# Attention with values as 64-column weights, two heads per output bank, and probabilities normalised before the transpose

### What is the reference?

```python
# each of the three, per head; bias/mask where there is one
s = einsum("qd,kd->qk", q, k) * scale + bias
p = softmax(s, axis=-1)                 # over the keys
o = einsum("qk,kd->qd", p, v)           # 512 queries x 64
# sparse (first block):  16 heads, one shared key/value head, causal, 128..512 keys, top-128 mask
# latent (second block):  8 heads, 4 blocks of 128 queries with 768 keys, 2 with 256 keys
# odd layer (second block): 8 neighbourhood heads (768 keys, the first 512 with a bias),
#                           then 8 grouped-query heads (768 keys, no bias)
```

### What was edited?

The value product changes sides: the values of 128 keys (128x64) become the weights and the transposed probabilities (128 queries) move, so the output is features x tokens at once. The two heads of a pair write partitions 0 to 63 and 64 to 127 of the same bank, their products alternating by key block; items are ordered with the two heads of a block next to each other. Dividing by the sum can no longer be done on the output, whose partitions are now features, so VectorE multiplies the probabilities themselves (128 x keys) by the reciprocal before they are transposed. In VectorE's program this stands, for item i-1, ahead of the maximum of item i. The output transposes and the 128x64 scalings go; a copy (and in the sparse stage a VectorE subtraction for the low half, which replaces two GpSimd passes) takes each finished bank. Buffers of transposed probabilities go from 2 to 4, query buffers from 2 to 4.

```diff
-                self.items = [(p, hh, b) for p in range(npairs) for hh in range(2) for b in range(nqb)]
+                self.items = [(p, hh, b) for p in range(npairs) for b in range(nqb) for hh in range(2)]
...
-                for i in range(n + 5):
-                    p = (i - 4) // (2 * self.nqb) - 1 if i >= 5 and (i - 4) % (2 * self.nqb) == 0 else None
-                    yield i, i if i < n else None, i - 2 if 2 <= i <= n + 1 else None, i - 3 if 3 <= i <= n + 2 else None, p
+                for i in range(n + 4):
+                    pair = (i - 4) // 2 if i >= 4 and i % 2 == 0 and i - 4 < n else None
...
+                    yield i, i if i < n else None, i - 1 if 1 <= i <= n else None, i - 2 if 2 <= i <= n + 1 else None, pair, done
...  TensorE
-                        e.wait_ge(*st.at("exp", t))
+                        e.wait_ge(*st.at("p_scaled", t))
...
-                        for j in range(nt):
-                            e.mm(self.obanks[w % 2][:, 0:64], self.PT[w % 2][:, col(j)], self.V(h, b, j), j == 0,
-                                 j == nt - 1).then_inc(*P.up(("value", w)))
...
+                        for j in range(nt):
+                            for hh in range(2):
+                                e.mm(self.obanks[k % 2][par(hh), at:at + 128], self.V(2 * p + hh, b, j),
+                                     self.PT[(2 * pair + hh) % 4][:, col(j)], j == 0, j == nt - 1).then_inc(*P.up(("value", pair)))
...  VectorE
+                    if x is not None:
+                        p, hh, b = self.items[x]
+                        nk, masked = self.nkeys(b), self.mask(2 * p + hh, b)
+                        mx, m2, s1, s2, rc = self.scratch(x)
+                        v.wait_ge(*st.at("exp", x))
+                        if masked is not None and masked[0] < nk:
+                            v.tt(s1, s1, s2, ALU.add).then_inc(*D.up())
+                            v.wait_ge(*D.now())
+                        v.rec(rc, s1).then_inc(*D.up())
+                        v.wait_ge(*D.now())
+                        pb = self.SB_[x % 3]
+                        v.ts(pb[:, 0:nk], pb[:, 0:nk], rc, None, ALU.mult).then_inc(*D.up(("p_scaled", x)))
                     if self.parts and s is not None and s % self.nqb == 2:
-                        self.parts.dve(v, D, s // self.nqb + 1)
+                        self.parts.dve(v, D, s // self.nqb + 2)
                     if s is not None:
...                     (the maximum of item s, unchanged)
+                    if done is not None and self.rest:
...
+                        v.tt(self.rest(p)[:, b0 * 128:b0 * 128 + n], self.obanks[done % 2][:, 0:n],
+                             self.out(p)[:, b0 * 128:b0 * 128 + n], ALU.subtract).then_inc(*D.up(("attended", done)))
...
-                    if w is not None:
...
-                        v.wait_ge(*st.at("value", w))
...
-                        v.ts(self.OV[p % 2][:, at:at + 64], self.obanks[w % 2][:, 0:64], rc, None, ALU.mult).then_inc(
-                            *D.up(("value_read", w)))
```

More of the change, by code:

```diff
@@ L432, in program @@
         MOD2 = alloc(192)
-        SMALL = alloc(700)
+        SMALL = alloc(380)
         spos = [0]
@@ L438, in small @@
             spos[0] += n
-            assert spos[0] <= 700
+            assert spos[0] <= 380
             return a
@@ L1162, in act @@
                         e.wait_ge(*w)
-                    if h >= 2:
-                        e.wait_ge(*self.st.at("score", self.nqb * (h - 1) - 1))
+                    if h >= 4:
+                        e.wait_ge(*self.st.at("score", 2 * self.nqb * (h // 2 - 1) - 1))
                     e.act(self.slots(h)[0][1][y, :], self.queries(h)[y, :], ACT.Copy).then_inc(*A.up(("q_hi", h)))
@@ L1178, in program, with __init__ @@
         class Attention:
-            def __init__(self, st, npairs, nqb, passes, V, nkeys, mask, out, q_ready, u0=0, parts=None, out_free=lambda p: []):
-                self.out_free = out_free
+            def __init__(self, st, npairs, nqb, passes, V, nkeys, mask, out, q_ready, u0=0, parts=None, rest=None):
                 self.st, self.npairs, self.nqb, self.passes, self.V, self.parts = st, npairs, nqb, passes, V, parts
-                self.nkeys, self.mask, self.out, self.q_ready = nkeys, mask, out, q_ready
+                self.nkeys, self.mask, self.out, self.q_ready, self.rest = nkeys, mask, out, q_ready, rest
                 self.u0 = u0
-                self.items = [(p, hh, b) for p in range(npairs) for hh in range(2) for b in range(nqb)]
+                self.items = [(p, hh, b) for p in range(npairs) for b in range(nqb) for hh in range(2)]
+                self.chunks = [(p, b0, min(nqb, b0 + 4)) for p in range(npairs) for b0 in range(0, nqb, 4)]
                 widest = max(nkeys(b) for b in range(nqb))
                 self.score_banks = [PSB[:, 0:1024], PSB[:, 1024:2048]] if widest > 512 else banks[0:4]
-                self.SB_, self.PT, self.ST_ = tiles(3, widest), tiles(2, widest), tiles(6, 8)
-                self.OV = tiles(2, 128 * nqb)
+                self.SB_, self.PT, self.ST_ = tiles(3, widest), tiles(4, widest), tiles(6, 8)
                 self.tbanks, self.obanks = banks[4:6], banks[6:8]
@@ L1196, in steps, with chunk_of @@
                 n = len(self.items)
-                for i in range(n + 5):
-                    p = (i - 4) // (2 * self.nqb) - 1 if i >= 5 and (i - 4) % (2 * self.nqb) == 0 else None
-                    yield i, i if i < n else None, i - 2 if 2 <= i <= n + 1 else None, i - 3 if 3 <= i <= n + 2 else None, p
+                for i in range(n + 4):
+                    pair = (i - 4) // 2 if i >= 4 and i % 2 == 0 and i - 4 < n else None
+                    done = None
+                    if i >= 5 and i % 2:
+                        p, _, b = self.items[i - 5]
+                        done = next((k for k, (cp, _, end) in enumerate(self.chunks) if cp == p and end == b + 1), None)
+                    yield i, i if i < n else None, i - 1 if 1 <= i <= n else None, i - 2 if 2 <= i <= n + 1 else None, pair, done
+            def chunk_of(self, p, b):
+                return next(k for k, (cp, b0, end) in enumerate(self.chunks) if cp == p and b0 <= b < end)
             def scratch(self, i):
@@ L1207, in pe @@
                 u = self.u0
-                for i, s, t, w, p_out in self.steps():
+                for i, s, _, t, pair, _ in self.steps():
                     if hook:
@@ L1234, in pe @@
                             u += 1
-                    if w is not None:
[L1236 to L1240, removed]
-                        for j in range(nt):
-                            e.mm(self.obanks[w % 2][:, 0:64], self.PT[w % 2][:, col(j)], self.V(h, b, j), j == 0,
-                                 j == nt - 1).then_inc(*P.up(("value", w)))
[L1244 to L1252, removed]
+                    if pair is not None:
+                        p, _, b = self.items[2 * pair]
+                        k, nt = self.chunk_of(p, b), self.nkeys(b) // 128
+                        if k >= 2:
+                            e.wait_ge(*st.at("attended", k - 2))
+                        for hh in range(2):
+                            e.wait_ge(*st.at("p_T", 2 * pair + hh))
+                        at = (b - self.chunks[k][1]) * 128
+                        for j in range(nt):
+                            for hh in range(2):
+                                e.mm(self.obanks[k % 2][par(hh), at:at + 128], self.V(2 * p + hh, b, j),
+                                     self.PT[(2 * pair + hh) % 4][:, col(j)], j == 0, j == nt - 1).then_inc(*P.up(("value", pair)))
             def act(self, e, hook=None):
@@ L1256, in act @@
                 u = self.u0
-                for i, s, t, w, p_out in self.steps():
+                for i, s, _, t, _, done in self.steps():
                     if hook:
                         u = hook(i, u)
+                    if done is not None:
+                        p, b0, end = self.chunks[done]
+                        n = (end - b0) * 128
+                        e.wait_ge(*st.at("value", (p * self.nqb + end) - 1))
+                        ahead = [] if self.rest else [("attended", done)]
+                        e.act(self.out(p)[:, b0 * 128:b0 * 128 + n], self.obanks[done % 2][:, 0:n], ACT.Copy).then_inc(
+                            *A.up(("out_hi", done), *ahead))
                     if t is not None:
@@ L1264, in act @@
                             e.wait_ge(*st.at("transposed", u))
-                            if t >= 2:
-                                e.wait_ge(*st.at("value", t - 2))
-                            e.act(self.PT[t % 2][:, lo:lo + n], self.tbanks[u % 2][:, 0:n], ACT.Copy).then_inc(*A.up(("tbank", u), ("p_T", t)))
+                            if t >= 4:
+                                e.wait_ge(*st.at("value", t // 2 - 2))
```

(72 more changed lines are left out.)

### Where does the old version spend its time?

One profiled execution on the slowest core, in us unless ns is written; L12 is line 12 of the kernel. 1 busy time (PEld: TensorE's weight loads), 2 busy tenths in 40 slices (PEclk: granted clock), 3 DMA queues, 4 the chain that ended last, 5 costly groups with the idle time before them and its releaser, 6 DMA issues.

```text
span 3623.9 us, 41293 instructions
## 1 busy us (share of the span) xinstructions
PE 3432.4 (95%) x16636; PEld 2600.9 (72%) x16636; DVE 1610.4 (44%) x3108; ACT 1239.9 (34%) x2276; POOL 1059.0 (29%) x910
## 2 busy tenths in 40 slices
PE   7999999889899999989899998999998999999998
PEld 3346888558788865647788856888886559948886
DVE  7744446486566676223455514112124117421223
ACT  2413233357332235035433314211114217633222
POOL 0233444462344410021255402222322021014443
PEclk9999999999999999989899999999999999999999
DMA  7424555110355541100011121111111111012222
GB/s 295 184 91 160 202 202 208 70 47 3 149 198 197 197 170 47 47 25 10 24 46 38 27 81 47 47 70 70 51 66 53 70 44 45 1 47 93 93 100 86
DMA packets 67614, 335.43 MB, mean 93 GB/s; under 512 B 32416, under 2 KB 35424, under 8 KB 42592
## 3 DMA queue, kind: packets, MB, share of 16 engines
q1 hardware_dynamic: 66560, 330.56, 24.8%
q10 hardware_dynamic: 864, 2.24, 0.2%
HBM read 325.86 MB, written 6.91 MB: 92 GB/s over the span
## 4 chain that ended last, share of the span: by engine, by line
PE 78%; DVE 9%; ACT 5%; DMA 3%; POOL 2%; issue 2%; SPq 1%; POOLq 0%; DVEq 0%; ACTq 0%
PE PSB L556 15%; PE PSB L648 14%; PE PSB L652 14%; PE PSB L649 14%; PE PSB L1242 4%; PE PSB L1223 3%; PE PSB L1232 2%; PE PSB L2962 1%; DVE SB L389 1%; DMA SB<-in_ada 1%; PE PSB L1791 1%; PE PSB L2403 1%; DVE SB L1635 1%; POOL SB L2715 1%; DVE SB L1633 1%
## 5 line engine op out<-in xcount | busy, mean ns | idle before, releaser
L652 PE MATMUL PSB<-R,WSR 128*128 128x512 f32 x2556 | 871.9, 371 | 0.0
L556 PE MATMUL PSB<-SB 128*128 128x512 f32 x1760 | 654.8, 534 | 11.7 <-ACT SB L1452 9.2
L622 POOL TENSOR_TENSOR WSR<-SB,ahead 128x1024 fp32r<-128x1024 f32 x164 | 392.9, 2397 | 674.1 <-ACT ahead L591 674.1
L556 PEld LDWEIGHTS PSB<-SB 128*128 128x128 f32 x1760 | 338.6, 193 | 325.2 <-issue 298.9
L648 PE MATMUL PSB<-R,ahead 128*128 128x512 f32 x1528 | 561.9, 368 | 0.0
L649 PE MATMUL PSB<-R,ahead 128*128 128x512 f32 x1528 | 546.0, 367 | 0.0
L652 PEld LDWEIGHTS PSB<-R,WSR 128*128 128x128 f32 x2556 | 449.5, 189 | 64.1
L622 POOL TENSOR_TENSOR WSR<-SB,ffn_weights 128x1024 fp32r<-128x1024 f32 x96 | 230.1, 2397 | 391.1 <-ACT ffn_weights L591 391.1
L648 PEld LDWEIGHTS PSB<-R,ahead 128*128 128x128 f32 x1528 | 286.9, 188 | 63.0
L648 PE MATMUL PSB<-R,ffn_weights 128*128 128x512 f32 x868 | 324.5, 374 | 7.2 <-POOL WSR L622 7.2
L649 PEld LDWEIGHTS PSB<-R,ahead 128*128 128x128 f32 x1528 | 286.9, 188 | 48.3
(11 more groups left out here) (368 smaller groups left out, 4887.2 us busy)
## 6 DMA issues: line engine op xcount, KB each, us to landing
SB<-in_w SPq DMA_DIRECT2D x95, 2048.0 KB, 8.0
SB<-in_ada SPq DMA_DIRECT2D x96, 1024.0 KB, 5.1
SB<-gate_rows SPq DMA_DIRECT2D x12, 512.0 KB, 4.0
SB<-in_rpb SPq DMA_DIRECT2D x8, 448.0 KB, 4.2
spill<-SB SPq DMA_DIRECT2D x1, 3072.0 KB, 9.7
SB<-gate_rows SPq DMA_DIRECT2D x24, 128.0 KB, 3.8
SB<-spill SPq DMA_DIRECT2D x1, 3072.0 KB, 10.0
SB<-in_x SPq DMA_DIRECT2D x8, 256.0 KB, 6.5
```

Of the source, the lines that this page charges most:

```text
L556: ins = e.mm(banks[ring[(g + c) % len(ring)]][0:m, 0:n], t[:, 0:m], xs[k][:, lo:lo + n], k == 0, k == nkt - 1)
L622: e.tt(lr, t, hf, ALU.subtract).then_inc(*G.up(("lo", j)))
L652: ins = e.mm(b[:, 0:n], wl, xh[:, lo:lo + n], False, last)
```

### How fast was the old version?

| what | value |
|---|---|
| time, median of 3 runs | 3624.48 us (3619.25 to 3625.34) |
| span of the profiled execution | 3623.9 us (its own time outside the profile is not given) |
| TensorE busy | 3432.4 us, 95% of the span |
| VectorE / ScalarE / GpSimd busy | 1610.4 / 1239.9 / 1059.0 us |
| L1242 value products, all three stages | 192.9 us busy, 1,536 records for 768 products |
| L1250 turning the outputs back | 13.8 us busy, 88 transposes |
| L1341 reciprocal of a sum | 0.15 us each |
| L1327 + L1330 maximum with mask, neighbourhood heads | 0.751 + 0.083 + 0.154 us, after a maximum of the 256 others (L1322) of 0.421 us |
| L1284 + L1286 exponentials, neighbourhood heads | 0.722 us and 0.459 us, each with a 0.19 us read of its sum |
| L1327, L1284 sparse stage, mean over 128, 256, 384 and 512 keys | 0.486 us and 0.559 us |
| L1173, L1174, L1176 query parts, per neighbourhood / grouped-query / sparse head | 0.64 + 0.94 / 0.69 / 0.89 us on VectorE |

### Faster or slower?

Change in run time: +2.3%.

The changed kernel takes 3705.72 us (median of 4 runs, 3702.27 to 3712.24) against 3621.86 us before (median of 4 runs): slower, ratio 1.0228, 95% interval 1.0215 to 1.0242. The prediction was 3703 us. The profiled execution has a span of 3710.4 us; before it was 3623.9 us.

The account below looks back on a forecast made before the run. TensorE was taken to bound latent and grouped-query items before, a VectorE-ScalarE loop after the change. Sparse +47, neighbourhood +38, grouped-query +6 and latent -12 sum to +79 us, giving 3703 us, range 3655 to 3745.

Parts of the forecast that it names:

- The turn of the ring: VectorE and ScalarE, per item: maximum, exponentials, sum read, reciprocal, scaling and handovers in sequence, 2.87 us for 768 keys, 3.04 with query parts.
- The stages: Change per stage from turn against old pace: sparse +47 us, neighbourhood +38, grouped-query +6, latent -12.
- The scaling's length: VectorE's multiplication of an item's probabilities: about 0.62 us, extended from 486 ns for 512 columns.
- TensorE's relief: On TensorE, 13.8 us of output transposes go and 192.9 us of value products shrink, at best to half.
- The term that was off: Latent items: 118 us of turns plus projections that break in, about 148 us in all, so -12 us.
- The total: Whole kernel: the stage changes sum to +79 us, so 3703 us.
- The way to the other side: Faster case: VectorE-ScalarE loop shorter or hidden, TensorE still the bound, value products halve; up to 110 us, about 3550; chance 0.09.

### Why was the prediction right?

The main cause: the changed kernel is 2.3% slower (3705.72 against 3621.86 us) because VectorE's program puts the scaling of an item's probabilities ahead of the maximum of the next item. The scaling must wait for the exponentials, the exponentials wait for their maximum, and the next maximum waits in VectorE's queue behind the scaling. With that one block moved behind the next maximum, all else as it was, the kernel took 3619.81 us, 86 us less and the time of before within 0.2%.

VectorE here does its instructions in the order in which they are written: it stood idle 1.06 us in each grouped-query turn, in front of a reciprocal, while the maximum of the next item was queued behind it with its scores finished (in the turn looked at, 1.04 us before the idle time began). The Trainium skill, "TensorE: Matmul & The Clock Gate", section "Architectural detail: the array is 16× 32×32, not 1× 128×128", says that ScalarE and VectorE take their queues strictly first in, first out; the trace agrees, with that 1.06 us.

Point by point:

- *The turn of the ring.* It was summed from maximum, exponentials, sum read, reciprocal, scaling and handovers to 2.87 us for 768 keys without a mask; measured 2.74. The handovers were taken a little too long: the next maximum starts 0.54 us after the scaling does, 0.08 us ahead of its recorded end. Neighbourhood items were to need 4.15 us with their query parts; in the trace a turn without the parts took 3.66 us and one with them, once in four, 4.83 to 4.96.
- *The stages.* Sparse was to lose 47 us and lost 47.3; neighbourhood heads 38 and 37.1; grouped-query heads 6 and 6.8. The sparse stage loses most not because its ring is long but because its pace before was the fastest, and it has 64 items: from maximum to maximum an item took 2.22 us on average, before 1.52. Neighbourhood items took 4.08 against 2.79, grouped-query items 2.90 against 2.76. A ring costs what it exceeds the old pace by. Some of the close match is luck. The prediction put both sides a little high (2.3, 4.15 and 3.04 us against 1.55, 2.94 and 2.94, the latter from windows that take in the ends of the stages), and the two errors cancel. For the grouped-query heads its own product, 32 times 3.04, gives 97 against 94 us, so 3; it said 6 without a reason.
- *The scaling's length.* It was extended from 486 ns for 512 columns to 0.62 us for 768; the trace has 0.62.
- *TensorE's relief.* The value products were to shrink to half at best: their busy time fell from 192.9 to 120.7 us, and to 103.5 us in the run with neither ring nor scaling, where TensorE waits little. The forecast that this relief would not reach the end was right: in the grouped-query stage TensorE was busy 83.38 us instead of 93.30, and the stage became 6.8 us longer.
- *The term that was off.* The latent stage was to gain 12 us and gained 5.6. The prediction had it at 148 us: 118 us of turns, and 30 for the projections of queries and keys that break in. The turns were right, 119 us in the trace of the changed kernel. The projections were given too little, with no row of the trace behind the figure: VectorE's program has, ahead of a scaling, an instruction that waits for their last product, 35.2 us in six waits, and the six turns with one are 35 us longer together than turns without. The ends of the stage, 4.5 us, were left out; so were those of the stage before, which was taken as 160 us and was 164.1 with them. Taking the ring away would have helped little: with the maximum first the stage took 156.7 us, with neither ring nor scaling 153.2. There TensorE sets the pace. It is busy for 141.58 of these 153.2 us, and its products make 82% of the chain of waits (L1230 scores, L1252 value products, L1239 transposes; L2040, L2047 and L2052 projections):

```profile
by line: PE PSB L1230 32.8%; PE PSB L1252 16.6%; PE PSB L1239 14.8%; PE PSB L2040 9.3%; ACT SB L1275 4.8%; ACT SB L2062 4.7%; PE PSB L2052 4.6%; PE PSB L2047 4.3%; issue 1.8%; ACT SB L2449 1.5%; PE PSB L2328 1.2%; SPq L2308 1.1%; ACT SB L12
```

- *The total.* That it came within 3 us is luck in part: the latent stage was put 6 us too low, while the time of before from which the total was counted, 3624.48 us, lies 2.6 us above the median that now stands. The two errors pull in opposite directions.
- *The way to the other side.* "TensorE remains the bound everywhere" and up to 110 us to win: with ring and scaling both away, so that the division by the sums is missing, the kernel took 3583.67 us, 40 us below before (3623.97 us in that comparison). So even then it won less than half of the named prize.

Two other explanations were open after the trace. The first, that VectorE has too much to do (its busy time in the sparse stage rose from 76 to 96 us), fails twice: the run with the maximum first does the same work without the loss, and the run with the scaling left out, which has less VectorE work than before (218.94 us busy in the four stages against 258.60), was still slower than before (3633.88 us, ratio 1.003). As a second cost the work remains: with the maximum first it takes 36 us. The second explanation, a slower TensorE, fails on the first of these runs. TensorE's granted clock did fall, from 0.97 of its 2.4 GHz to 0.71 in the sparse stage, where part of the time is thus at 1.2 GHz, with pauses of up to 1.8 us in front of the transposes; but it is back at 0.93 when the block is moved. That alone does not part the clock from the ring, since the two went together. The waits do: in the sparse stage VectorE waited for no product of TensorE at all, and ScalarE 8 times, 5.4 us in all, for transposes. So, the end of the stage aside, a slow TensorE can have held up the ring there by about 5 of the 47.3 us at most. In the neighbourhood stage, at a clock of 0.83, neither engine waited for TensorE after the first item.

That the ring acts without any added work was shown on the kernel before: with one wait of the maximum for the exponentials of the item before, it took 3641.75 us, 18 us more. In the changed kernel the parts come out so: the rest of the change is worth -40 us (3583.67 against 3623.97 with neither ring nor scaling), the ring without scaling +50 (3633.88 - 3583.67), the scaling inside the ring +72 (3705.72 - 3633.88). Outside the ring the same scaling cost 36 us (3619.81 - 3583.67). The ring costs more here than in the kernel before for two reasons, seen in the sparse and neighbourhood stages together: it is longer (230.8 us with the scaling left out, against 214.0 in the kernel before with the wait), and the pace without it is faster (182.7 against 193.3). The scaling costs twice as much inside the ring because there it lengthens the turn, while outside part of it hides: in the three stages without the latent one its 69.8 us of VectorE work lengthened the stages by 66.2 us inside the ring, and 62.9 us of it by 36.8 outside.

### What carries over to other kernels?

On an engine that works in program order, look at where each instruction stands, and not only at how long it is: if item i's first step stands behind item i-1's last step, and that step waits for another engine that waits for item i-1's first step, the stages run one after the other, however low the busy shares. Add up one turn from the trace's rows and compare it with the pace of each stage before. Work moved from a full engine to an idle one is cheaper outside such a ring, though not free: the scaling cost 36 us there and 72 inside. Here the order alone decided between +84 us and -4 us.

### What did the runs show of the hardware?

Two heads' value products with 64-column weights, alternating between the two halves of the output partitions, go nearly twice as fast as one head's products did before: 24 records in 1.53 us, against 12 in 1.45 us for the 128-column weights with 64 columns moving, as the timelines of the kernel after and of the kernel before show:

```profile
3205.18 1.53 PE L1252 MATMUL PSB<-SB 128*64 128x128 f32 x24
3206.64 0.97 PE L1230 MATMUL PSB<-odd_keys,XCR 128*128 128x512 f32 x4
```

```profile
3113.11 1.45 PE L1242 MATMUL PSB<-SB 128*128 128x64 f32 x12
3114.37 0.96 PE L1223 MATMUL PSB<-odd_keys,XCR 128*128 128x512 f32 x4
```

That is 64 ns a record with 128 columns moving. By these durations a product goes 1.9 times as fast. Counted from the start of the group to the start of the scores that follow, it is 1.46 us for 24 records against 1.26 us for 12, 1.7 times. Whether the halves work at the same time or the shorter weight load does it was not taken apart. The Trainium skill, "TensorEngine Tiling (Array Packing)", section "Performance Considerations", advises this very swap, with two column tiles, for an operand of 64 columns, and its section "Theoretical Speedup" gives up to twice the speed; the trace agrees, with 1.7 to 1.9 times per product.

At the switch between such half-width products and full-width ones TensorE's weight loads show gaps of 0.17 us and a little more that the trace puts down to "issue" (29 such gaps, 5.3 us in all, in the grouped-query window; none there in the kernel before, whose products are all full-width). Two of them, in the kernel after:

```profile
3205.18 1.29 PEld L1252 LDWEIGHTS PSB<-SB 128*64 128x64 f32 x24 [0.17 <-issue]
...
3206.64 0.76 PEld L1230 LDWEIGHTS PSB<-odd_keys,XCR 128*128 128x128 f32 x4 [0.17 <-issue]
```

The Trainium skill, "TensorEngine Tiling (Array Packing)", section "Key Properties", says that a change of tiling drains the engine; the gap agrees with that, at 0.17 us.
